# A loop over groups of four experts with eight places for 2 MB weight chunks, and first bias and scatter as fp32r high and low products

## The chip, the core and the metric

The kernel runs on one core of one Trainium2 chip. The metric is the device time of an execution in microseconds (us). An engine is named by its work: TensorE (PE in the profile; PEld is its weight load), VectorE (DVE), ScalarE (ACT), GpSimd (POOL) and SyncE (SP, which here only issues DMAs).

## What is computed

One decoder block on 256 tokens of width 1024 in float32: two token mixers, a residual sum, then a mixture of 32 experts of which each token uses four. The part that fills most of the time is the last:

```python
def moe(h, w_router, b_router, w1, b1, w2, b2):
    logits = hf @ w_router + b_router
    top_vals, top_idx = lax.top_k(logits, 4)
    gates = jax.nn.softmax(top_vals, axis=-1)
    combine = jnp.sum(one_hot(top_idx, 32) * gates[..., None], axis=1)
    for e in range(32):
        gu = hf @ w1[e] + b1[e]                       # 1024 x 2048
        g_ = jnp.minimum(gu[:, :1024], 7.0)
        u_ = jnp.clip(gu[:, 1024:], -7.0, 7.0)
        act = g_ * jax.nn.sigmoid(1.702 * g_) * (u_ + 1.0)
        out = out + combine[:, e:e + 1] * (act @ w2[e] + b2[e])   # 1024 x 1024
```

An expert has 8 MB of first and 4 MB of second weights, 403 MB for all 32 in the profile's units. All of them are read whatever the routing says. The output is `rmsnorm(x + moe(...))`.

## The kernel before

The first 180 us hold the mixers, the output projection and the routing. The dense weights of that part are split into an fp32r high and an fp32r low part (ScalarE copies with rounding, VectorE subtracts), and a product is three fp32r products: high by high, high by low, low by high (`three`, L993).

Each expert gets 64 slots for tokens (`SLOTS`). Experts go in pairs: TensorE gathers the tokens of a pair with one-hot matrices (`gather`, L1227) while it works on the pair before. Expert `e` then runs as `expert` (L1245) writes it out on TensorE: the first matrix (L1263, 64 matmul records into the banks GA and UA), in every first expert of a pair the transposes of the gate matrix (L1278), the gather of half a later pair (L1232), the transposes of the activation (L1287), the first bias of the next expert for UA (`bias1`, L1184 to L1189), the second matrix (L1307, 32 records into YT), the first bias for GA, and in every second expert the scatter of the pair (L1316): gate matrix by result, added in four banks YSUM that hold the residual. The second bias of all experts is one product per quarter of the output (L1272), placed in experts 0 to 3.

Between the two matrices the other engines work: VectorE clips (L942, L943), multiplies (L945, L949) and selects the next bias row (L841), ScalarE takes the sigmoid (L626) and copies the transposed activation (L633). Behind the second matrix ScalarE copies one half of YT (L638) and VectorE the other (L954) into `ys`, which the scatter reads. On ScalarE and VectorE the experts are a hardware loop over groups of four; on TensorE and SyncE all 32 are written out for the first round. Further rounds are there for an expert with more than 64 tokens; they don't run with these inputs.

Weights arrive as 192 chunks of 2 MB, six per expert (four of the first matrix, two of the second), all issued by SyncE in order (L348 to L354). There are ten places in SBUF. Chunk `c` goes to the place that has been free for longest, which is that of chunk `c`-10 from chunk 10 on. SyncE waits with each issue until the steps of that chunk are done (`chunks_used`, 2 steps per chunk, 12 per expert). The first ten wait for what lay there before, such as the split buffers (free at the last projection piece) or the residual's input. Place 0 (`o_masks`) covers the final norm's gain, so it is given up two experts ahead of the end; GpSimd loads the gain then (`gain_free`, L421). The wait of GpSimd for `piece_used` at L417 stands ahead of the loads of both biases.

## Time and profile before

| | before |
|---|---|
| time, median of 3 runs | 1122.57 us (1121.92 to 1122.87) |
| time of the profiled execution | 1122.16 us |
| its span | 1120.4 us |
| granted TensorE clock, mean | 0.999 of full speed |
| busy: TensorE / VectorE / ScalarE | 95% / 23% / 18% |
| chain that ended last | TensorE 72%, DMA 20%, VectorE 6% |
| read from HBM | 435.47 MB, 391 GB/s over the span |

The span runs from the first to the last instruction of the program. A row of the chain or of the timeline gives a start, a length and what ran. In a timeline, the bracket behind a row is the time for which the engine had been idle and what ended it. The chain is followed back from the last instruction, each time to what released it; a "DMA" piece in it starts at the issue and ends at the landing of the transfer.

### The profile page before, as it was taken

The numbers are of one execution on the slowest core, as the hardware profiler recorded it, in microseconds if no ns is written. First come the engines' busy times: TensorE is split into PE (matmuls) and PEld (weight loads), VectorE is DVE, ScalarE is ACT, GpSimd is POOL, SyncE is SP. The second block draws the span as 40 slices with busy tenths as digits, with TensorE's granted clock in tenths as the row PEclk, the third lists the DMA queues.
The fourth block names the chain that finished last, engine by engine and source line by source line (L and its number), as shares of the span: only waits on it lengthen the run. The fifth ranks groups of instructions, "written<-read, shape, count | busy, mean of one in ns | idle before, by whom it ended". The sixth has DMA issues, their size and how long they took to land.

```text
span 1120.4 us, 12179 instructions
## 1 busy us (share of the span) xinstructions
PE 1066.2 (95%) x5148; PEld 474.3 (42%) x5148; DVE 263.1 (23%) x595; ACT 199.7 (18%) x343; POOL 17.6 (2%) x26
## 2 busy tenths in 40 slices
PE   5999999999999999999999999999999999998996
PEld 5987776333333333333333333333333333332332
DVE  4866574111111111111111111111111111110112
ACT  5555643100100010001010010001000100010002
POOL 1100020000000000000000000000000000000000
PEclk9999999999999999999999999999999999999999
DMA  9954379999999999999999999999999999999993
GB/s 347 346 187 150 113 303 381 424 428 428 426 426 428 427 426 428 426 427 428 427 425 427 429 426 424 429 427 426 427 427 426 428 427 426 426 427 427 425 429 128
DMA packets 41732, 437.31 MB, mean 390 GB/s; under 512 B 4056, under 2 KB 5264, under 8 KB 16848
## 3 DMA queue, kind: packets, MB, share of 16 engines
q1 hardware_dynamic: 40288, 431.54, 92.3%
q0 software_dynamic: 1104, 4.75, 1.1%
q8 instruction: 42, 0.69, 0.3%
q10 hardware_dynamic: 288, 0.25, 0.1%
q14 instruction: 10, 0.08, 0.0%
HBM read 435.47 MB, written 2.11 MB: 391 GB/s over the span
## 4 chain that ended last, share of the span: by engine, by line
PE 72%; DMA 20%; DVE 6%; issue 1%; ACT 1%; DVEq 0%; SPq 0%; ACTq 0%
PE bank L1263 29%; DMA place<-in_w 19%; PE bank L1307 17%; PE bank L1189 5%; PE bank L996 4%; PE bank L997 4%; PE bank L998 4%; PE bank L1316 4%; PE bank L1287 2%; DVE r L949 1%; DVE r L945 1%; DVE r L943 1%; PE bank L1232 1%; DVE r L942 1%; DMA ring<-in_w_in 1%
## 5 line engine op out<-in xcount | busy, mean ns | idle before, releaser
L1263 PE MATMUL bank<-place,r 128*64 128x512 f32 x2048 | 449.2, 594 | 11.1 <-DMA place<-in_w 9.9
L1263 PEld LDWEIGHTS bank<-place,r 128*64 128x64 f32 x2048 | 143.2, 137 | 312.9 <-issue 291.3
L1307 PE MATMUL bank<-place,r 128*64 128x512 f32 x1024 | 226.8, 595 | 0.0
L942 DVE TENSOR_SCALAR r<-bank 128x512 f32<-128x512 f32 x32 | 22.1, 692 | 487.8 <-PE bank L1263 487.8
L1307 PEld LDWEIGHTS bank<-place,r 128*64 128x64 f32 x1024 | 70.7, 137 | 153.9 <-issue 153.9
L626 ACT ACTIVATE r<-r 128x512 f32<-128x512 f32 x32 | 20.2, 630 | 530.1 <-DVE r L942 530.1
L954 DVE COPY gffn<-bank 64x512 f32<-64x512 f32 x32 | 22.2, 694 | 277.8 <-PE bank L1307 277.8
L674 DVE TENSOR_TENSOR wl<-ring,wh 128x1024 fp32r<-128x1024 f32 (+1 forms) x52 | 64.1, 1241 | 46.4 <-ACT wh L462 45.7
L1189 PE MATMUL bank<-r 32*64 32x512 f32 x264 | 70.9, 613 | 0.0
L1232 PEld LDWEIGHTS bank<-r,hs 128*128 128x128 f32 x544 | 63.3, 192 | 14.4 <-issue 13.7
L1232 PE MATMUL bank<-r,hs 128*128 128x128 f32 x544 | 68.1, 278 | 0.0
L462 ACT ACTIVATE wh<-ring 128x1024 fp32r<-128x1024 f32 (+1 forms) x52 | 54.0, 1045 | 67.6 <-PE bank L998 65.0
L638 ACT ACTIVATE gffn<-bank 64x512 f32<-64x512 f32 x32 | 18.9, 589 | 237.8 <-PE bank L1307 237.8
L1316 PE MATMUL bank<-gffn,r 128*128 128x512 f32 x128 | 59.2, 605 | 0.0
L996 PE MATMUL bank<-wh,hTh 128*128 128x512 f32 x128 | 51.6, 403 | 0.4 <-DVE hTl L693 0.4
L997 PE MATMUL bank<-wl,hTh 128*128 128x512 f32 x128 | 50.0, 391 | 0.0
L998 PE MATMUL bank<-wh,hTl 128*128 128x512 f32 x128 | 50.0, 390 | 0.0
L1287 PE MATMUL bank<-cst,r 128*128 128x128 f32 x128 | 20.9, 286 | 23.6 <-DVE r L949 23.6
L1316 PEld LDWEIGHTS bank<-gffn,r 128*128 128x128 f32 x128 | 23.0, 189 | 35.9 <-issue 23.0
L996 PE MATMUL bank<-hTh,wh 128*128 128x256 f32 x88 | 25.9, 294 | 2.3 <-DVE hTl L683 2.3
L996 PEld LDWEIGHTS bank<-wh,hTh 128*128 128x128 f32 x128 | 24.0, 188 | 7.2 <-issue 1.5
L612 ACT ACTIVATE r<-bank 128x512 f32<-128x512 f32 x34 | 20.3, 597 | 35.0 <-PE bank L1232 35.0
(176 smaller groups left out, 593.2 us busy)
## 6 DMA issues: line engine op xcount, KB each, us to landing
place<-in_w SPq DMA_DIRECT2D x192, 2048.0 KB, 30.2
ring<-in_w_in SPq DMA_DIRECT2D x16, 1024.0 KB, 12.9
ring<-in_w_out SPq DMA_DIRECT2D x4, 1024.0 KB, 5.0
ring<-in_w_branch_pool SPq DMA_DIRECT2D x2, 1024.0 KB, 5.0
ring<-in_w_branch_attn SPq DMA_DIRECT2D x2, 1024.0 KB, 4.9
ring<-in_w_in SPq DMA_DIRECT2D x2, 768.0 KB, 10.2
xs<-in_x SPq DMA_DIRECT2D x2, 512.0 KB, 5.3
skew_dram<-row_dram POOLq DMA_DIRECT2D x1, 1024.0 KB, 8.2
```

Source lines behind the costliest of these rows:

```text
L462: nc.scalar.activation(piece_cols(wh[:, n % LOOK, :], n), ring_piece(n), ACT.Copy).then_inc(high_ready, 1)
L674: nc.vector.tensor_tensor(piece_cols(wl[:, n % LOOK, :], n), ring_piece(n), piece_cols(wh[:, n % LOOK, :], n).bitcast(f32), ALU.subtract)\
L942: nc.vector.tensor_scalar(gclip, GA[:, :], LIMIT, None, ALU.min).then_inc(gclip_ready, 1)
L996: mm(o, ah, bh, start=start and first_in_bank, stop=False, skip_group_check=True)
L997: mm(o, ah, bl, start=False, stop=False, skip_group_check=True)
L998: return mm(o, al, bh, start=False, stop=stop, skip_group_check=True)
L1189: mm(bk[part, :], sel[rows, :], b1s[rows, :], start=True, stop=False)
L1232: ins = mm(GATHER[:, k * P:(k + 1) * P], hs[:, b, d], pick[:, b, :], start=b == 0, stop=b == TB - 1)
L1263: ins = mm(bk[part, :], xgT[i // 2 % 2][:, k, own], w[:, c1:c1 + HALF], start=False, stop=k == KD - 1)
L1287: ins = nc.tensor.transpose(GA[:, c * P:(c + 1) * P], act[:, c * P:(c + 1) * P], ident)
L1307: ins = mm(YT[part, :], a_k, w[:, kk, c1:c1 + HALF], start=k == 0, stop=k == KD - 1)
L1316: mm(YSUM[2 * b + c][:, :], gT[:, b * P:(b + 1) * P], ys[:, c, :], start=False, stop=True, skip_group_check=True).then_inc(scattered, 1)
```

## The change

The weights' plan with ten places is kept for the first 24 chunks (four experts) only, and of these the last eight use eight different places: places 0 (`o_masks`) and 9 (`o_xs`) aren't refilled from chunk 16 on. The other 28 experts run on eight places. TensorE and SyncE pass through them in a hardware loop over seven groups of four experts, in which the counts that a wait needs are computed from the loop's register. With that, chunk 19 and all later ones wait for chunk `c`-8. The final gain's load waits for the last chunk in place 0, which is now chunk 10.

The first bias is loaded twice over (512 KB instead of 256 KB), ScalarE rounds it to fp32r (`bg`, `bu`), VectorE subtracts to form the low part in the rows of the second copy, and one fp32r product of 128 rows replaces the four records of `bias1`. `sel` becomes a block-diagonal matrix of fp32r ones.

The scatter becomes `three`: gates and results are each split into high (ScalarE) and low (VectorE), for both halves of YT. It is issued behind the next expert's first matrix instead of at the end of a pair's second expert, the last one behind all experts.

```diff
@@ -108,8 +108,10 @@
...
-        ys = gffn.rearrange("p (c n) -> p c n", c=2)
+        ysh = nc.alloc_sbuf_tensor_at("ysh", [P, D], f32r, offset=base + 4 * o_gffn)[:, :].rearrange("p (c n) -> p c n", c=2)
...
         pT = r1[:, 6912:7680].rearrange("p (r s) -> p r s", r=2)
...
-        b1s = r1[:, 2048:2560]
+        bg = at("bg", o1 + 2048, HALF, f32r)
         b2s = r1[0:2 * NE, 2560:3072]
 
 
         xgT = [r1[:, o:o + 1024].rearrange("p (k s) -> p k s", k=KD) for o in (3072, 4352)]
-        gT = r1[:, 4096:4352]
+        gTh = at("gTh", o1 + 4096, SEQ, f32r)
...
         gclip = r1[:, 5376:5888]
         act = r1[:, 5888:6400]
-        actT = r1[:, 6400:6912]
+        actT = gclip
+        assert o_xs - o_wr >= HALF
+        ysl = [at("ysl0", o1 + 6400, HALF, f32r), at("ysl1", o_wr, HALF, f32r)]
         parts = r1[:, 6400:6656]
...
-        sel = r1[:, 7168:7232]
+        sel = at("sel", o1 + 7552, P, f32r)
         iota_r = r1[:, 7232:7296]
@@ -179,6 +184,7 @@
...
+        b1s = rt[:, 464:1488].rearrange("p (i n) -> p i n", i=2)
@@ -197,6 +203,7 @@
...
+        bu = new("bu", HALF, f32r)
@@ -249,16 +256,18 @@
...
-        y_ready, y1_ready, scattered = sem("y_ready"), sem("y1_ready"), sem("scattered")
+        y_high, y_low, scattered = sem("y_high"), sem("y_low"), sem("scattered")
+        gT_low = sem("gT_low")
+        b1_high, b1_split = sem("b1_high"), sem("b1_split")
         iota_ready = sem("iota_ready")
...
 
...
         first = [
-            (o_masks, END - 2 * CHUNKS),
+            (o_masks, END - ERING),
             (o_bias + 3 * CHUNK, END),
             (o_bias, END),
             (o_gates, END),
@@ -267,7 +276,7 @@
...
-            (o_xs, END),
+            (o_xs, END - ERING),
@@ -281,12 +290,8 @@
...
-        last = {}
-        for c, p in enumerate(plan):
-            if first[p[0]][1] == END:
-                last[p[0]] = c
-        slots = [plan[c] for c in sorted(last.values())[:ERING]]
-        assert all(c <= END - ERING + n for n, c in enumerate(sorted(last.values())[:ERING]))
+        slots = plan[END - ERING:]
@@ -359,6 +364,9 @@
...
+            with sp.Fori(1, NE // GROUP) as g:
+                load_group(0, g)
@@ -415,7 +423,7 @@
...
-            pool.dma_start(b1s, b1).then_inc(b1_loaded, 16)
+            pool.dma_start(b1s, b1.rearrange("i p n -> p i n")).then_inc(b1_loaded, 16)
@@ -591,6 +599,9 @@
...
+            a.wait_ge(b1_loaded, 16)
+            nc.scalar.activation(bg, b1s[:, 0, :], ACT.Copy).then_inc(b1_high, 1)
+            nc.scalar.activation(bu, b1s[:, 1, :], ACT.Copy).then_inc(b1_high, 1)
@@ -626,7 +637,7 @@
...
-                            nc.scalar.activation(gT, YT[:, 0:SEQ], ACT.Copy).then_inc(gT_ready, 1)
+                            nc.scalar.activation(gTh, YT[:, 0:SEQ], ACT.Copy).then_inc(gT_ready, 1)
@@ -635,7 +646,9 @@
...
-                        nc.scalar.activation(ys[own, 0, :], YT[0:SLOTS, :], ACT.Copy).then_inc(y_ready, 1)
+                        for c in range(2):
+                            nc.scalar.activation(ysh[own, c, :], YT[c * SLOTS:(c + 1) * SLOTS, :], ACT.Copy)\
+                                .then_inc(y_high, 1)
@@ -838,12 +851,21 @@
...
-                nc.vector.tensor_copy(sel, fold[:, bass.ds(e, 1)].to_broadcast([P, SLOTS])).then_inc(sel_ready, 1)
+                for half in (slice(0, SLOTS), slice(SLOTS, 2 * SLOTS)):
+                    ins = nc.vector.tensor_copy(sel[half, half], fold[half, bass.ds(e, 1)].to_broadcast([SLOTS, SLOTS]))
+                ins.then_inc(sel_ready, 1)
...
             v.wait_ge(router_loaded, 48)
             nc.vector.tensor_tensor(wr, wr, gcol.unsqueeze(2).to_broadcast([P, KD, NE]), ALU.mult).then_inc(wr_ready, 1)
+            nc.vector.memset(sel[0:SLOTS, SLOTS:2 * SLOTS].bitcast(f32), 0.0)
+            nc.vector.memset(sel[SLOTS:2 * SLOTS, 0:SLOTS].bitcast(f32), 0.0)
             make_sel(0)
+            for i, t in enumerate((bg, bu)):
+                v.wait_ge(b1_high, i + 1)
+                for lo_rows in (slice(NE, 2 * NE), slice(3 * NE, 4 * NE)):
+                    nc.vector.tensor_tensor(t[lo_rows, :], b1s[lo_rows, i, :], t[lo_rows, :].bitcast(f32), ALU.subtract)\
+                        .then_inc(b1_split, 1)
 
@@ -948,10 +970,15 @@
...
-
-                        v.wait_ge(chunks_used, u * STEPS + STEPS)
+                        if i % 2 == 0:
+                            v.wait_ge(gT_ready, r * PAIRS + g * (GROUP // 2) + i // 2 + 1)
+                            nc.vector.tensor_tensor(gTl, YT[:, 0:SEQ], gTh.bitcast(f32), ALU.subtract).then_inc(gT_low, 1)
+
                         own = slice((i % 2) * SLOTS, (i % 2 + 1) * SLOTS)
-                        nc.vector.tensor_copy(ys[own, 1, :], YT[SLOTS:2 * SLOTS, :]).then_inc(y1_ready, 1)
+                        for c in range(2):
+                            v.wait_ge(y_high, 2 * u + c + 1)
+                            nc.vector.tensor_tensor(ysl[c][own, :], YT[c * SLOTS:(c + 1) * SLOTS, :],
+                                                    ysh[own, c, :].bitcast(f32), ALU.subtract).then_inc(y_low, 1)
 
@@ -1181,12 +1208,10 @@
...
-            def bias1(bk, q0):
-
-
-                for q, part in ((q0, lo), (q0 + 1, hi)):
-                    rows = slice(q * NE, (q + 1) * NE)
-                    mm(bk[part, :], sel[rows, :], b1s[rows, :], start=True, stop=False)
+            def bias1(bk, t):
+
+
+                mm(bk[:, :], sel, t, start=True, stop=False)
 
@@ -1205,13 +1230,13 @@
...
-            pe.wait_ge(b1_loaded, 16)
-            bias1(GA, 0)
+            pe.wait_ge(b1_split, 4)
...
             ins.then_inc(router_done, 1)
-            bias1(UA, 2)
@@ -1239,20 +1264,30 @@
...
-                    pe.wait_ge(chunk_loaded[i], (u4 - NE // GROUP) * (16 * TURNS) + 16 * (loads + c // ERING + 1))
+                    pe.wait_ge(chunk_loaded[i], u4 * (16 * TURNS) + 16 * (loads + c // ERING + 1 - TURNS))
                 return place[i]
+
+            def scatter(experts):
+
+                pe.wait_ge(y_low, 2 * experts)
+                for b in range(TB):
+                    t = slice(b * P, (b + 1) * P)
+                    for c in range(2):
+                        three(YSUM[2 * b + c][:, :], gTh[:, t], gTl[:, t], ysh[:, c, :], ysl[c],
+                              False, True).then_inc(scattered, 1)
 
...
                 for k in range(KD):
                     if i % 2 == 0 and k % 4 == 0:
-                        if written_out and e == 0 and k == 4:
@@ -1263,7 +1298,7 @@
...
-                if written_out and e < GROUP:
+                if written_out:
@@ -1271,6 +1306,8 @@
...
+                if late and i % 2 == 0 and not (written_out and i == 0):
+                    scatter(u)
@@ -1288,13 +1325,12 @@
...
-                bias1(UA, 2)
+                bias1(UA, bu)
...
                 if i % 2 == 0:
-                    pe.wait_ge(gT_ready, r * PAIRS + pair + 1)
+                    pe.wait_ge(gT_low, r * PAIRS + pair + 1)
                 else:
-                    pe.wait_ge(y_ready, u)
-                    pe.wait_ge(y1_ready, u)
@@ -1306,15 +1342,9 @@
...
-                bias1(GA, 0)
-                if i % 2:
-
-                    pe.wait_ge(y_ready, u + 1)
-                    pe.wait_ge(y1_ready, u + 1)
-                    for b in range(TB):
-                        for c in range(2):
-                            mm(YSUM[2 * b + c][:, :], gT[:, b * P:(b + 1) * P], ys[:, c, :],
-                               start=False, stop=True, skip_group_check=True).then_inc(scattered, 1)
+                bias1(GA, bg)
+                if i % 2 and not late:
+                    scatter(u + 1)
@@ -1323,8 +1353,12 @@
...
-            for e in range(NE):
-                expert(0, e // GROUP, e % GROUP)
+            for i in range(GROUP):
+                expert(0, 0, i)
+            with pe.Fori(1, NE // GROUP) as g:
+                for i in range(GROUP):
+                    expert(0, g, i)
@@ -1385,7 +1419,7 @@
...
-        "b1": b1[0].reshape(NE, 4, HALF).transpose(1, 0, 2).reshape(4 * NE, HALF), 
+        "b1": b1[0].reshape(NE, 4, HALF).transpose(1, 0, 2).repeat(2, axis=0).reshape(2, P, HALF),
```

## Rows read from the trace of the kernel before

**Rows 1.** The page, parts 1 and 4: busy shares, and the chain by engine.
```profile
PE 1066.2 (95%) x5148; PEld 474.3 (42%) x5148; DVE 263.1 (23%) x595; ACT 199.7 (18%) x343; POOL 17.6 (2%) x26
...
PE 72%; DMA 20%; DVE 6%; issue 1%; ACT 1%; DVEq 0%; SPq 0%; ACTq 0%
```
**Rows 2.** Busy time by stretch: engines, granted clock, DMA share, GB/s.
```profile
190.00:250.00 60.00, 58.84 (x292) 23.93 (x292) 10.25 (x31) 8.15 (x14) 0.00 (x0) 1.00 1.01 427
...
950.00:1050.00 100.00, 91.99 (x431) 32.85 (x431) 14.43 (x33) 10.58 (x17) 0.56 (x1) 1.00 1.01 427
```
**Rows 3.** The chain in order of time, around 800 us: start, us, what.
```profile
788.30 13.91 PE bank L1263 x64
...
806.76 7.04 PE bank L1307 x32
...
813.82 41.81 DMA place<-in_w
```
**Rows 4.** Timeline of TensorE ahead of the experts: start, us, what, forms.
```profile
175.77 0.39 PE L996 MATMUL bank<-wh,hTh 128*128 128x512 f32 x1
176.00 0.39 PE L997 MATMUL bank<-wl,hTh 128*128 128x512 f32 x1
```
**Rows 5.** The chain in order of time, experts 1 and 2.
```profile
222.34 13.88 PE bank L1263 x64
...
240.79 7.02 PE bank L1307 x32
...
248.82 3.63 PE bank L1316 x8
252.45 13.88 PE bank L1263 x64
266.33 1.05 PE bank L1272 x2
...
267.75 1.79 PE bank L1232 x16
```
**Rows 6.** Timeline of ScalarE between expert 1's matrices.
```profile
239.83 0.60 ACT L633 ACTIVATE r<-bank 128x512 f32<-128x512 f32 x1
```
**Rows 7.** Waits of TensorE for the activation: us in total, times, longest.
```profile
PE bank L1287 <- DVE r L949: 23.6, 28, 0.9
```
**Rows 8.** Landings of chunks issued at 180.0, 236.3 (its row behind) and 262.9 us.
```profile
DMA to landing us min/median/max: 7.7/7.7/7.7
...
L334 SPq DMA_DIRECT2D place<-in_w x1: 328/328/328, 236.3 to 236.3; - x1
...
DMA to landing us min/median/max: 16.5/16.5/16.5
...
DMA to landing us min/median/max: 14.4/14.4/14.4
```
**Rows 9.** Timeline of GpSimd: the final gain's load.
```profile
1003.99 0.56 POOL L422 DMA_DIRECT2D gfin<-in_final_norm  x1 [841.76 <-PE bank L1263]
```
**Rows 10.** Timeline of ScalarE and VectorE ahead of the experts.
```profile
178.74 0.63 ACT L443 ACTIVATE hs<-xs 128x512 f32<-128x512 f32 x1 [6.93 <-DVE xs L854]
...
178.01 2.73 DVE L854 TENSOR_TENSOR xs<-bank,xs 128x512 f32<-128x512 f32 x4 [5.73 <-PE bank L998]
...
186.16 0.41 DVE L877 SCALAR_TENSOR_TENSOR r<-bank,stat,br 128x32 f32<-128x32 f32 x2 [0.42 <-PE bank L1212]
```
**Rows 11.** DMA issues between 161 and 162 us: KB each, us to landing.
```profile
r<-in_b POOLq DMA_DIRECT2D x1, 256.0 KB, 9.0
r<-in_b POOLq DMA_DIRECT2D x1, 128.0 KB, 10.5
```
**Rows 12.** Timeline behind the last expert's second matrix.
```profile
1109.13 0.59 ACT L638 ACTIVATE gffn<-bank 64x512 f32<-64x512 f32 x1 [7.43 <-PE bank L1307]
...
1110.51 1.28 ACT L454 ACT_TABLE_LOAD   x1 [0.80 <-issue]
```
**Rows 13.** Timeline of VectorE across its loop's back edge.
```profile
304.52 0.69 DVE L954 COPY gffn<-bank 64x512 f32<-64x512 f32 x1 [8.68 <-PE bank L1307]
305.26 0.98 DVE L934 TENSOR_SCALAR r<-r,r 128x64 f32<-128x64 f32 x4
```

More of the change, by code:

```diff
@@ L110, in hybrid_block @@
         fold = cst[:, K_FOLD:K_FOLD + NE + 1]
+        o_gffn = top[0]
         gffn = new("gffn", D)
-        ys = gffn.rearrange("p (c n) -> p c n", c=2)
+        ysh = nc.alloc_sbuf_tensor_at("ysh", [P, D], f32r, offset=base + 4 * o_gffn)[:, :].rearrange("p (c n) -> p c n", c=2)
+        o_wr = top[0]
         wr = new("wr", KD * NE).rearrange("p (k e) -> p k e", k=KD)
@@ L145, in hybrid_block @@
         table = r1[0:BUCKETS, 6400:6400 + NH]
-        b1s = r1[:, 2048:2560]
+        bg = at("bg", o1 + 2048, HALF, f32r)
         b2s = r1[0:2 * NE, 2560:3072]
         xgT = [r1[:, o:o + 1024].rearrange("p (k s) -> p k s", k=KD) for o in (3072, 4352)]
-        gT = r1[:, 4096:4352]
+        gTh = at("gTh", o1 + 4096, SEQ, f32r)
+        gTl = at("gTl", o1 + 7296, SEQ, f32r)
         gclip = r1[:, 5376:5888]
         act = r1[:, 5888:6400]
-        actT = r1[:, 6400:6912]
+        actT = gclip
+        assert o_xs - o_wr >= HALF
+        ysl = [at("ysl0", o1 + 6400, HALF, f32r), at("ysl1", o_wr, HALF, f32r)]
         parts = r1[:, 6400:6656]
         combT = r1[0:2 * NE, 6912:7168]
-        sel = r1[:, 7168:7232]
+        sel = at("sel", o1 + 7552, P, f32r)
         iota_r = r1[:, 7232:7296]
@@ L251, in hybrid_block @@
         actT_done, actT_ready = sem("actT_done"), sem("actT_ready")
-        y_ready, y1_ready, scattered = sem("y_ready"), sem("y1_ready"), sem("scattered")
+        y_high, y_low, scattered = sem("y_high"), sem("y_low"), sem("scattered")
+        gT_low = sem("gT_low")
+        b1_high, b1_split = sem("b1_high"), sem("b1_split")
         iota_ready = sem("iota_ready")
         out_saved = sem("out_saved")
-        END = NE * CHUNKS
+        END = GROUP * CHUNKS
         first = [
-            (o_masks, END - 2 * CHUNKS),
+            (o_masks, END - ERING),
             (o_bias + 3 * CHUNK, END),
@@ L283, in hybrid_block @@
             free.append(c)
-        last = {}
-        for c, p in enumerate(plan):
-            if first[p[0]][1] == END:
-                last[p[0]] = c
-        slots = [plan[c] for c in sorted(last.values())[:ERING]]
-        assert all(c <= END - ERING + n for n, c in enumerate(sorted(last.values())[:ERING]))
+        slots = plan[END - ERING:]
+        assert len({p[0] for p in slots}) == ERING
         gain_free = 2 * (1 + max(c for c, p in enumerate(plan) if first[p[0]][0] == o_masks))
@@ L1248, in expert @@
                 written_out = isinstance(g, int)
+                late = isinstance(r, int)
                 pair = g * (GROUP // 2) + i // 2
                 own = slice((i % 2) * SLOTS, (i % 2 + 1) * SLOTS)
-                own_chunk = (e if written_out else i) * CHUNKS
+                own_chunk = i * CHUNKS
                 for k in range(KD):
                     if i % 2 == 0 and k % 4 == 0:
-                        if written_out and e == 0 and k == 4:
+                        if written_out and i == 0 and k == 4:
                             gather(1)
@@ L1290, in expert @@
                 pe.wait_ge(sel_ready, u + 2)
-                bias1(UA, 2)
+                bias1(UA, bu)
                 if i % 2 == 0:
-                    pe.wait_ge(gT_ready, r * PAIRS + pair + 1)
+                    pe.wait_ge(gT_low, r * PAIRS + pair + 1)
                 else:
-                    pe.wait_ge(y_ready, u)
-                    pe.wait_ge(y1_ready, u)
+                    pe.wait_ge(y_low, 2 * u)
                 pe.wait_ge(actT_ready, u + 1)
@@ L1308, in expert @@
                     ins.then_inc(chunks_used, 1)
-                bias1(GA, 0)
-                if i % 2:
-                    pe.wait_ge(y_ready, u + 1)
-                    pe.wait_ge(y1_ready, u + 1)
-                    for b in range(TB):
-                        for c in range(2):
-                            mm(YSUM[2 * b + c][:, :], gT[:, b * P:(b + 1) * P], ys[:, c, :],
-                               start=False, stop=True, skip_group_check=True).then_inc(scattered, 1)
+                bias1(GA, bg)
+                if i % 2 and not late:
+                    scatter(u + 1)
             pe.wait_ge(pick_ready, 1)
@@ L1325, in _ @@
             ins.then_inc(combT_done, 1)
-            for e in range(NE):
-                expert(0, e // GROUP, e % GROUP)
+            for i in range(GROUP):
[3 more added lines that the diff above has]
+                    expert(0, g, i)
+            scatter(NE)
             pe.wait_ge(count_ready, 1)
```

## The prediction

> **What bounds the kernel now.** I read the page first. TensorE is busy for 95% of the span and stands in 72% of the chain that ended last, DMA in 20% [rows 1]. Such shares can't say which of two nearly full resources sets the end. The stage table can: at 190 us as at 1050 us the DMA share is 1.01 and the rate 427 GB/s, with TensorE 98% busy in the one stretch and 92% in the other [rows 2]. The ten stretches between 190 and 1095 us all show 1.00 or 1.01; the weight stream never pauses there. The chain in order of time shows it from the other side [rows 3]. Until 813.8 us it is TensorE work, 13.9 us for an expert's first matrix and 7.0 us for the second. From there on it goes back over transfers of about 42 us, and the first matrix waits for the chunk that has just landed. TensorE began with chunks in hand, ate its lead, and lives on what lands. So the end is where the stream ends, plus what follows the last chunks. TensorE's speed counts only where it decides when the stream may go on, or behind the last chunk.
>
> **Prices on TensorE.** An fp32r product of 512 columns is recorded with 0.39 us, but the next starts 0.23 us later [rows 4]. The records overlap, so 0.23 is the price. The scatter becomes 12 of them, 2.7 us for the 3.63 us of before [rows 5], 0.9 us less per pair of experts. A first-bias group takes 1.00 us (from the end of the second matrix at 240.79+7.02 to the scatter at 248.82 [rows 5]) and becomes one product, 0.23 us. Of an expert's two groups the one ahead of the second matrix can't give 0.77: ScalarE's copy of the transposed activation ends at 239.83+0.60=240.43 and the matrix starts at 240.79 [rows 5, 6], so some 0.3 us are to be had before the copy is the later one. The group behind the second matrix gives all of 0.77. The scatter moves to where TensorE waits for VectorE's activation, 0.8 us each time [rows 7], and fills that wait in the even experts.
>
> Per pair before: 2 x (13.9 + 3.6 between the matrices + 1.0 + 7.0 + 1.0) + 3.6 = 56.6 us. After, odd expert: 13.9 + 3.6 + 0.7 (the copy) + 7.0 + 0.2 = 25.4; even: 13.9 + 2.7 + 0.4 + 2.0 (transposes, gather) + 0.7 + 0.7 + 7.0 + 0.2 = 27.6; together 53.0, thus 3.6 us less per pair, 58 us over 16 pairs. Twelve chunks of 2.10 MB at 427 GB/s take 58.9 us. The saving is worth nothing once the lead is gone, which it now is at about 450 us; from there TensorE waits 2.9 us per expert.
>
> **What becomes of the stream.** Chunks are counted from 0, each 2.10/427 = 4.9 us. Up to chunk 18 all ten places are refilled as before. Chunk 19 was issued at 236.3 us, when expert 1's first matrix had freed chunk 9's place (222.34+13.88=236.22), and landed 16.5 us later, at 252.8, right behind the chunks ahead of it [rows 5, 8]. Now it waits for chunk 11, the end of expert 1's second matrix, 240.79+7.02=247.8 us. That comes earlier by 0.4 us (start, below), by 0.2+0.8 (expert 0's groups) and by 0.3, so at 246.1. A chunk issued onto an idle stream took 7.7 us to land (that of 180.0 us) [rows 8]; it lands at about 254.0, 1.2 us late. Chunks 20 to 23 wait for places that expert 2's first matrix frees. It ran from 252.45; now it starts at 252.45-0.4-1.0-1.1-3.6 = 246.3, since the scatter is no longer ahead of it, and they are in time. Chunk 24, the first of the loop, waits for chunk 16, the first half of expert 2's second matrix: 246.3+13.9+1.05 (second bias) +2.7 (scatter) +2.2 (gate transposes and gather) [rows 5] +1.3 (activation transposes and copy) +3.6 = 271.0, landing at 278.8 at the earliest. It landed at 262.9+14.4=277.3 [rows 8], would land at 278.5 with the 1.2 us, so 0.3 more is lost. After that each place comes free sooner than the stream needs it. I charge 1.5 us. An issue with a computed address on SyncE is not in the trace: it costs between nothing (from chunk 25 on it stands ahead of a full queue) and 1 us (three issues of 0.33 us); I take 0.3, near the lower end, as it counts at chunk 24 alone. Eight places hold 39 us of stream and TensorE's longest stretch without freeing one is some 10 us, so later the queue doesn't run dry. A queue 16.5 us deep gave the same rate as one of 42 us [rows 2, 3, 8].
>
> The final gain's load (0.52 MB, 1.2 us of stream) was issued at 1004.0 us [rows 9], in the full stream. Now its place is done after chunk 10, and the load goes at about 243 us, ahead of the hole before chunk 19. It costs nothing there, and the stream ends 1.2 us sooner. If the hole isn't there, the cost has only moved.
>
> **Start.** The two bias groups ahead of expert 0 save 1.5 us of TensorE, but VectorE's routing chain is the later one soon: its first step had waited only 0.42 us for TensorE [rows 10]. I take -0.4. The added copies (2 x 0.6 on ScalarE) and subtractions (4 x 0.7 on VectorE) lie in idle time of 6.9 and 5.7 us [rows 10], if the first bias has landed. GpSimd issued it at 161.1 us and 256 KB took 9.0 us [rows 11]; the second bias is queued behind it, and is needed only behind expert 0's first matrix. With 512 KB it takes between 9.6 us (0.26 MB more at the full rate) and 18 us (all of it doubled). I take 12 to 13 us, an estimate nearer to the lower end, as only the bytes double and not the start-up: landing by 174, done by 177, ahead of VectorE's next work at 178.0. At 18 us it lands at 179 and pushes the start by up to 3 us.
>
> **Tail.** 0.3 us less ahead of the last second matrix. Behind it ScalarE copies one half at 1109.13 and starts its table load at 1110.51, 1.38 us later [rows 12]. With two copies 0.5 us apart, load and squares come 0.5 us later. The scatter, ready at +2.0 us after both subtractions, has its first quarter at +2.9, ahead of the squares at +3.3. So +0.5.
>
> **Sum.** +1.5 +0.3 -1.2 -0.3 +0.5 = +0.8 us on the profiled execution, 1122.16 us for a span of 1120.4 (the start's -0.4 is in the 1.5). The median of the runs is 0.4 us above that execution; 1122.57+0.8 = 1123.4 us.
>
> **The rivals.**
> (A) As summed: 1123.4, own range 1121.5 to 1125.0. Chance 0.55.
> (B) The first bias lands late. For: the 128 KB load next to it took 10.5 us [rows 11]. Against: it may take 13 us before anything waits. Each us at the start moves chunk 19 and the end by one: up to 3 us, 1126.4. Chance 0.12.
> (C) TensorE's loop makes TensorE the bound, the slower side. The body of four experts holds over a thousand instructions and some 14 waits per expert on computed values. VectorE's loop passes its back edge in 0.05 us (304.52+0.69 to 305.26) [rows 13], but its body is small. TensorE has 4 x 2.9 = 11.6 us in hand per group: the loop decides only from there, or from 2.9 us per expert. At 3 us per expert the end is some 15 us later (1139); at 12 us at each of six back edges, some 5 us (1129). Chance 0.12, counted at 1129. The Trainium skill (Runtime: NRT & Kernel Launch, Instruction fetch mechanics) states that a taken branch to a page outside the fetched window waits for a DMA fetch of that page. By that rule each back edge would show one exposed fetch. The trace of before has no such branch on TensorE; priced by the slowest small load there, 10.5 us [rows 11], it would still fit under 11.6.
> (D) An fp32r product of the scatter costs its recorded 0.39 us: 4.7 us for twelve, and chunk 24 comes 2.0 us later. Against: in [rows 4] the weights change with each product too. 1125.4, chance 0.05.
> (E) No stall: the places come free just in time, and only the earlier gain load and the tail count. 1121.9, chance 0.11.
> (F) TensorE was the bound after all, as its 72% of the chain would have it: the 58 us come out, 1065. Against: the DMA share of 1.01 from 190 us. Chance 0.02.
> (G) The stream runs dry by 1 us in each of the loop's seven turns: 1130. Chance 0.03.
>
> **Range and chances.** Faster or slower means by over 0.2% (2.2 us), about what a measurement of this kernel can tell from no change. Within it lie (E), and (A) but for its upper end: same 0.62. Slower has (B), (C), (D), (G) and that end: 0.35. Faster is (F) and a little of (E): 0.03. The range is 1121.0 to 1127.0; it leaves out (C), (G), (F) and the worst of (B).
>
> **What would show it.** DMA share 1.00 from 190 us on but for a hole of about 1.5 us near 250; chunk 24 landing 1.5 to 2 us later than before; the chain on transfers from about 450 us; a pair of experts at 53 us before that; the second matrix 0.7 us behind the transposes; squares 3.3 us behind the last matrix. Wrong if TensorE waits over 3 us per expert in its loop, if there are holes in the stream later than 300 us, or if ScalarE waits for the first bias past 176 us.

## The result and the profile after

The median of 14 runs is 1120.13 us (1117.79 to 1122.36); in the same rounds the kernel before took 1122.57 us (1120.41 to 1123.68). The ratio is 0.9977 (95% interval 0.9970 to 0.9984): 2.4 us faster, just beyond the 0.2% that a measurement can tell, and 3.3 us below the forecast. The time lies under the lower end of the range. The profiled execution took 1120.49 us for a span of 1118.7, against 1122.16 for 1120.4 before.

The page of the kernel after, its parts 1, 3 and 4:

```profile
PE 1019.7 (91%) x5014; PEld 499.6 (45%) x5014; DVE 300.9 (27%) x682; ACT 220.2 (20%) x377; POOL 17.9 (2%) x26
...
q8 instruction: 18, 0.29, 0.1%
...
PE 59%; DMA 37%; DVE 2%; issue 1%; ACT 1%; SPq 0%; DVEq 0%; ACTq 0%
```

Beside [rows 1], TensorE has 46 us less work and the chain has moved from TensorE to DMA, 20% to 37%. The middle line plays no part in the prediction. It is a DMA queue that carries nothing but instructions, 18 packets of together 0.29 MB, thus 16 KB each; such a packet is called a block below. The same line of the page of the kernel before:

```profile
q8 instruction: 42, 0.69, 0.3%
```

Stages of the kernel after: stretch, its length, busy time of TensorE, its weight load, VectorE, ScalarE and GpSimd, granted clock, DMA share, GB/s.

```profile
245.00:250.00 5.00, 5.00 (x25) 1.64 (x23) 2.29 (x7) 1.18 (x2) 0.00 (x0) 1.00 0.92 331
250.00:255.00 5.00, 5.00 (x26) 1.70 (x24) 0.72 (x5) 0.00 (x0) 0.00 (x0) 1.00 0.97 406
255.00:260.00 5.00, 5.00 (x26) 1.73 (x24) 0.00 (x0) 0.00 (x0) 0.00 (x0) 1.00 0.99 400
...
235.00:285.00 50.00, 48.95 (x236) 21.11 (x234) 10.74 (x25) 6.24 (x11) 0.56 (x1) 1.00 0.99 409
...
950.00:1050.00 100.00, 90.22 (x439) 37.84 (x439) 18.27 (x42) 13.24 (x22) 0.00 (x0) 1.00 1.01 428
```

The stream is full but for the predicted hole near 250 us [rows 2]. Over 235 to 285 us it moves 409 GB/s where before it moved 428: 19 x 50 = 0.95 MB or 2.2 us are missing, and the 0.52 MB of the final gain are inside, 1.2 us more. By this count the weights behind it are 3.4 us late. The landings give more. The row of chunk 24, the first of the loop, in the kernel after:

```profile
L339 SPq DMA_DIRECT2D place<-in_w x1: 353/353/353, 272.4 to 272.4; - x1
...
DMA to landing us min/median/max: 9.6/9.6/9.6
```

It lands at 282.0 us and landed at 277.3 [rows 8], 4.7 us later. Of that 0.6 is a shift between the two traces, as chunk 17, ahead of the hole, lands 0.6 us later too. The other 4.1 come in two steps: 2.5 us are lost up to chunk 23, and 1.6 at chunk 24 itself.

The chain of the kernel after in order of time, from expert 6 on:

```profile
355.06 13.88 PE bank L1298 x64
...
400.82 7.09 PE bank L1343 x32
408.34 13.88 PE bank L1298 x64
...
443.12 30.07 DMA place<-in_w
...
826.27 3.65 PE bank L1298 x16
...
885.11 3.65 PE bank L1298 x16
...
1002.78 3.65 PE bank L1298 x16
...
1051.82 3.68 PE bank L1298 x16
...
1091.03 3.68 PE bank L1298 x16
```

A pair of experts takes 408.34-355.06 = 53.3 us for the 56.6 of before, and from 443 us on the chain stands on transfers. Each row from 826 us on is the start on a chunk that has just landed. The first three are 12 and 24 chunks apart, 58.84 and 117.67 us, thus 4.90 us per chunk; the last two are 10 and 8 chunks further, 49.04 and 39.21 us, again 4.90. No landing is late. In the chain of the kernel before the distances, of 12 chunks each, aren't even:

```profile
855.67 3.68 PE bank L1263 x16
...
914.52 3.68 PE bank L1263 x16
...
973.35 3.68 PE bank L1263 x16
...
1033.43 3.68 PE bank L1263 x16
...
1093.83 3.68 PE bank L1263 x16
```

58.85, 58.83, 60.08, 60.40. The third has the gain's load in it, 1.25 us. The fourth has 1.5 us that no step of the prediction knew of. Its place can be seen in the timeline of TensorE before:

```profile
1084.18 2.37 PE L1263 MATMUL bank<-place,r 128*64 128x512 f32 x10 [0.80 <-DMA place<-in_w]
```

TensorE waits for a chunk at 1084 us, though the stream was full. At 1082.0 us the instruction queue had moved a block. Such late landings stand at 406.5, 628.7, 850.9 and 1084.1 us, each 1.4 us late (1.5 with the chunks beside it) and each 2.1 us behind a block. The blocks come once per 28 to 29 us, and every eighth has such a landing behind it. The kernel after fetches a block at 404.7 us and then none until TensorE has left the loop: its last two come at 1110.7 and 1113.8 us, behind the weights.

**The balance between the two traces.** Chunk 24 lands 4.7 us later in the trace after. Chunk 189 is begun at 1091.03 and was begun at 1093.83, 2.8 us earlier. So between them 7.5 us are gained, 1.25 by the gain load and 6.2 by something that the sum didn't hold; four late landings of 1.5 us would be that much. From there to the end of the last matrix it takes 1106.09-1091.03 = 15.06 us for 15.27 before, and behind it 12.6 us (of 1118.7) for 11.3. In all -2.8-0.2+1.3 = -1.7 us, the difference of the spans. The medians differ by 2.4, since the profiled execution lies 0.4 us above its median after and 0.4 below it before.

### The profile page after: what moved, and what is told of

Same layout as the page of the kernel before. It is cut to its first block, busy times and chain, and to the rows that moved or that the text cites. A ratio compares the mean times of both kernels' runs of the same rounds, so it can differ in the third digit from the quotient of the medians.

```text
span 1118.7 us, 12754 instructions
## 1 busy us (share of the span) xinstructions
PE 1019.7 (91%) x5014; PEld 499.6 (45%) x5014; DVE 300.9 (27%) x682; ACT 220.2 (20%) x377; POOL 17.9 (2%) x26
## 4 chain that ended last, share of the span: by engine, by line
PE 59%; DMA 37%; DVE 2%; issue 1%; ACT 1%; SPq 0%; DVEq 0%; ACTq 0%
DMA place<-in_w 36%; PE bank L1298 21%; PE bank L1343 13%; PE bank L1023 6%; PE bank L1025 5%; PE bank L1024 5%; PE bank L1257 3%; PE bank L1214 1%; DMA ring<-in_w_in 1%; PE bank L1324 1%; PE bank L1307 0%; PE bank L1315 0%; PE bank L1013 0%; PE bank L1149 0%; DVE hs L886 0%
## 5 line engine op out<-in xcount | busy, mean ns | idle before, releaser
L1298 PE MATMUL bank<-place,r 128*64 128x512 f32 x2048 | 458.5, 597 | 48.0 <-DMA place<-in_w 45.5
L1298 PEld LDWEIGHTS bank<-place,r 128*64 128x64 f32 x2048 | 141.4, 137 | 344.1 <-issue 271.1
L1343 PE MATMUL bank<-place,r 128*64 128x512 f32 x1024 | 226.8, 595 | 16.9 <-issue 15.3
L1343 PEld LDWEIGHTS bank<-place,r 128*64 128x64 f32 x1024 | 84.7, 137 | 140.7 <-issue 139.9
L980 DVE TENSOR_TENSOR ysl<-bank,ysh 64x512 fp32r<-64x512 f32 x64 | 44.1, 688 | 300.0 <-ACT ysh L650 299.0
L650 ACT ACTIVATE ysh<-bank 64x512 fp32r<-64x512 f32 x64 | 37.8, 591 | 231.9 <-PE bank L1343 231.2
L1023 PE MATMUL bank<-ysh,gTh 128*128 128x512 f32 x64 | 27.4, 427 | 1.7 <-DVE ysl L980 1.7
L1025 PEld LDWEIGHTS bank<-wh,hTl 128*128 128x128 f32 x128 | 24.0, 188 | 5.2
L1024 PEld LDWEIGHTS bank<-wl,hTh 128*128 128x128 f32 x128 | 24.1, 188 | 4.5
```

The lines of the kernel that those rows point to most:

```text
L650: nc.scalar.activation(ysh[own, c, :], YT[c * SLOTS:(c + 1) * SLOTS, :], ACT.Copy)\
L980: nc.vector.tensor_tensor(ysl[c][own, :], YT[c * SLOTS:(c + 1) * SLOTS, :], ysh[own, c, :].bitcast(f32), ALU.subtract).then_inc(y_low, 1)
L1023: mm(o, ah, bh, start=start and first_in_bank, stop=False, skip_group_check=True)
L1024: mm(o, ah, bl, start=False, stop=False, skip_group_check=True)
L1025: return mm(o, al, bh, start=False, stop=stop, skip_group_check=True)
L1298: ins = mm(bk[part, :], xgT[i // 2 % 2][:, k, own], w[:, c1:c1 + HALF], start=False, stop=k == KD - 1)
```

## The experiments

Three theories of the 6.2 us stood against each other; their letters are this section's own. **F**: blocks of TensorE's instructions share the DMA engines with the weights and delay them, and the loop has no more of them. **P**: the places, that is eight of them and computed issues, run better than ten. **A**: the shorter work on TensorE. All runs below were timed in 5 rounds, with the kernel before beside them (medians 1122.31 us for the first four and 1122.49 for the others). The last two columns are from the trace of one execution each: when chunk 24 lands, and how long it takes from there to the start on chunk 189. Without a late landing it would be 809.1 us, 165 chunks at the 117.67/24 = 4.903 us of the kernel after; a star marks the kernels that have the gain's load, 1.2 us, inside that time.

| kernel | median us (range) | ratio to before, 95% | blocks | chunk 24 lands | from there to chunk 189 |
|---|---|---|---|---|---|
| before | 1122.57 (1120.41-1123.68) | 1 | 42 | 277.3 | 816.5 * |
| after | 1120.13 (1117.79-1122.36) | 0.9977 (0.9970-0.9984) | 18 | 282.0 | 809.1 |
| TensorE written out | 1124.57 (1123.28-1127.14) | 1.0031 (1.0019-1.0043) | 41 | 280.1 | 814.3 |
| arithmetic alone | 1122.48 (1120.89-1123.69) | 1.0002 (0.9993-1.0011) | 41 | 277.6 | 815.0 * |
| loop alone | 1122.54 (1121.70-1123.67) | 1.0006 (0.9997-1.0015) | 18 | 284.4 | 809.3 |
| two groups ahead | 1119.01 (1118.28-1119.29) | 0.9973 (0.9963-0.9984) | 22 | 277.5 | 811.9 * |
| loop body of 8 | 1123.73 (1121.28-1125.48) | 1.0012 (1.0003-1.0021) | 46 | 277.7 | 816.6 * |
| filler in the tail | 1119.96 (1117.63-1120.78) | 0.9977 (0.9968-0.9986) | 18 | 279.5 | 809.1 |
| both | 1118.23 (1118.02-1118.79) | 0.9964 (0.9950-0.9977) | 22 | 277.2 | 811.9 * |
| gain load late | 1120.90 (1120.20-1121.81) | 0.9986 (0.9977-0.9995) | 18 | 281.2 | 810.4 * |

The last column sorts the kernels by their blocks. Beside the gain's load the kernels with 18 blocks lose 0.0 to 0.3 us there, those with 22 lose 1.6, and those with 41 to 46 lose 4.7 to 6.2, with a loop and without, with eight places and with ten, with the old arithmetic and the new.

**TensorE written out.** The kernel after, with its places and SyncE's loop kept; only TensorE's experts are written out again.

```diff
...
-            for i in range(GROUP):
-                expert(0, 0, i)
-            with pe.Fori(1, NE // GROUP) as g:
-                for i in range(GROUP):
-                    expert(0, g, i)
+            for e in range(NE):
+                expert(0, e // GROUP, e % GROUP)
```

> The changed kernel, with TensorE's 28 looped experts written out as constants; SyncE's loop, eight places and the arithmetic stay. Theory F (fetch): the weight stream got faster because TensorE's instructions are no longer fetched; the fetch queue of the written-out kernel had 42 blocks, the loop's 18, and every eighth fetch of before (404.3, 626.5, 848.7, 1082.0 us) stands 2 us ahead of a landing that is 1.4 us late. So about 40 blocks again, late landings again, the last first-matrix chunk some 5 us later than at 1091.0, and the time 5 us above the changed kernel's 1120.1, at 1125. Theory P (places): eight places instead of ten keep the DMA engines closer together. So no change, 1120. Theory A (arithmetic): TensorE's shorter work disturbs the stream less. So no change either, 1120.

It is 4.4 us slower than the kernel after by the medians (6 by the ratios), about what F expected. The line of its page:

```profile
q8 instruction: 41, 0.67, 0.2%
```

Its chain in order of time, the rows on the same chunks as above:

```profile
827.88 3.65 PE bank L1299 x16
...
887.54 3.65 PE bank L1299 x16
...
1005.52 3.65 PE bank L1299 x16
...
1054.78 3.68 PE bank L1299 x16
...
1094.33 3.68 PE bank L1299 x16
```

Against the chain after the lag is 1.6, 2.4, 2.7, 3.0 and 3.3 us: it grows through the loop's time, with the same issues and the same places. Chunk 24 had landed 1.9 us earlier here, so from there to chunk 189 the blocks cost 5.2 us. This tells F from P and A. The loss isn't as regular as in the kernel before: it comes behind five of every eight blocks, 0.1 to 0.7 us each, but over eight blocks it is again 1.5 us.

**Arithmetic alone.** The kernel before with the fp32r first bias and scatter and the scatter's new place; ten places, everything written out, the gain's load late.

```diff
-        b1s = r1[:, 2048:2560]
+        bg = at("bg", o1 + 2048, HALF, f32r)
```

(and the other arithmetic lines of the change's diff).

> The fp32r bias and scatter alone: all experts written out on TensorE and SyncE, ten places, final gain loaded late as before. Theory F: the stream of before with its fetches and no hole near 250 us; the last first-matrix chunk lands at 1093 to 1094 us as before; the tail of the changed kernel is 1.3 us longer than that of before, so 1123.5. Theory P: the same stream as before as well. Theory A: the stream runs as in the changed kernel and has no hole: 1116.

No difference from the kernel before can be measured. TensorE's 46 us less are worth nothing, so A falls. The start on chunk 189, at 1092.62 us, is 1.2 us earlier than before, and from there to the end it takes 28.1 us for 26.6, which takes the gain back. The 1.2 us are one late landing less (1.5 us, of which chunk 24 had lost 0.3 already). Late landings stand here at 406.3, 638.3 and 875.2 us, behind blocks at 404.2, 636.2 and 873.1, with what the chunks around them lose 1.5 us each. The eighth block after these comes at 1111.8 us, when the stream has ended. The blocks lie somewhat further apart here, eight of them in 232.0 and 236.9 us for 222.2 twice before. That would follow from TensorE waiting for chunks from an earlier time on.

**Loop alone.** The kernel before with the loops and the places of the change, and its old arithmetic.

```diff
...
-            (o_masks, END - 2 * CHUNKS),
+            (o_masks, END - ERING),
...
+            with sp.Fori(1, NE // GROUP) as g:
+                load_group(0, g)
```

> The loop and the eight places alone, on the kernel before: fp32 bias and scatter in their old places. The hole ahead of chunks 19 and 24 is wider, since TensorE frees their places later (247.8 and 274.6 us): about 5 us lost there. Theory F: some 5.6 us back from the missing fetches and 1.2 us from the early load of the final gain, so 1.6 us faster than before, 1121. Theory P: the same, as the eight places are here too. Theory A: nothing comes back but the 1.2 us, so 1126.5.

It is not faster either; 1.6 us had been expected. The stages near 250 us say why:

```profile
245.00:250.00 5.00, 5.00 (x21) 1.56 (x18) 1.98 (x8) 0.59 (x1) 0.38 (x1) 1.00 0.70 236
250.00:255.00 5.00, 5.00 (x18) 1.70 (x19) 0.34 (x3) 0.00 (x0) 0.00 (x0) 1.00 0.89 370
255.00:260.00 5.00, 5.00 (x26) 1.72 (x24) 0.00 (x0) 0.00 (x0) 0.00 (x0) 1.00 0.59 177
```

With the old arithmetic the places come free later, and chunk 24 is 7.1 us late instead of 4.7. That takes back what the fetches and the gain load give, 7.2 us: the start on chunk 189, at 1093.73 us, is only 0.1 us earlier than before. So neither half of the change is worth anything alone. In these traces the shorter TensorE work pays by making the hole smaller, and the loop pays where the hole is small.

**Two groups ahead.** The kernel after, with the plan of ten places for the first eight experts, written out, and six turns of the loop. The hole should go, since by then enough chunks are loaded.

```diff
...
-        END = GROUP * CHUNKS
+        END = 2 * GROUP * CHUNKS
...
-            with sp.Fori(1, NE // GROUP) as g:
+            with sp.Fori(2, NE // GROUP) as g:
```

> The changed kernel with two groups of four experts written out and ten places for the first 40 chunks, then a loop of six turns on eight places. TensorE's lead over the stream has shrunk by then, so the hole near 250 us (3.5 us late at chunk 24 against the start of the stream) goes; the final gain's load falls into the full stream again (1.2 us), and four more fetches cost 1 us. All theories: 1.3 us faster than the changed kernel, 1118.8, and the first-matrix chunk of the last expert lands at 1089.8. If no hole was lost there, the time stays at 1120.

Stages of this kernel:

```profile
245.00:250.00 5.00, 5.00 (x25) 1.65 (x23) 2.75 (x9) 1.18 (x2) 0.00 (x0) 1.00 1.01 429
250.00:255.00 5.00, 5.00 (x26) 1.67 (x24) 0.26 (x2) 0.00 (x0) 0.00 (x0) 1.00 1.02 433
```

The hole is gone and the median is 1.1 us lower, close to what was expected, though the two intervals overlap. Chunk 24 lands 4.5 us earlier than in the kernel after, the start on chunk 189 (1089.42 us) is only 1.6 us earlier. The difference of 2.9 us is the gain's load, in the full stream again (1.3 us, at chunk 37), and 1.5 us behind the blocks at 378, 404 and 432 us, when this kernel is still in its loop's first turn or ahead of it.

**Loop body of 8.** The kernel with two groups ahead, but TensorE's loop runs three turns of eight experts. Issues, places and matmuls are the same; the body is twice as long.

```diff
-            with pe.Fori(2, NE // GROUP) as g:
-                for i in range(GROUP):
-                    expert(0, g, i)
+            with pe.Fori(1, NE // GROUP // 2) as h:
+                for g in (2 * h, 2 * h + 1):
+                    for i in range(GROUP):
+                        expert(0, g, i)
```

> The kernel with two groups written out (1119.0 us), but TensorE's loop makes three turns over eight experts instead of six over four; everything else is the same. Theory F: what counts is whether the body stays in TensorE's instruction buffer. Eight experts are some 2170 instructions or 139 KB. The Trainium skill (Runtime: NRT & Kernel Launch, Instruction fetch mechanics) gives 128 KiB, 2048 instructions for TensorE; by that page this body doesn't fit, and the fetches go on to the end: 40 blocks instead of 22. From the runs alone: written out, 41 blocks against 18 made the last first-matrix chunk 3.3 us later (1094.3 against 1091.0), so here 1092 to 1093 instead of 1089.4, and 1122 us. If the body is kept all the same, nothing changes, 1119. A wait at the back edge would show as a gap on TensorE at the two jumps; it fits in the 2.9 us that TensorE has in hand per expert.

4.7 us slower than the kernel that it is made from (3 us had been expected). It is a loop, and still at least as many blocks come as with everything written out, up to the end:

```profile
q8 instruction: 46, 0.75, 0.3%
```

Its chain in order of time:

```profile
945.65 3.65 PE bank L1299 x16
...
1006.03 3.65 PE bank L1299 x16
...
1094.29 3.68 PE bank L1299 x16
```

The chain of the kernel with two groups ahead, on the last three of these chunks:

```profile
942.32 3.65 PE bank L1299 x16
...
1001.17 3.65 PE bank L1299 x16
...
1089.42 3.68 PE bank L1299 x16
```

The first three rows are 60.38 and 88.26 us apart; in the other kernel the distances are 58.85 and 88.25. So the loss comes as single late landings, here 1.5 us between 945.65 and 1006.03, and the lag of 3.3 us at its first row grows to 4.9.

Could it be the loop's back edge that costs the time, and not the blocks? TensorE does wait at it, as the timeline of this kernel shows at the first one (the second has 1.72 us), with three blocks fetched within 9.2 us there:

```profile
636.44 12.31 PE L1299 MATMUL bank<-place,r 128*64 128x512 f32 x48 [2.03 <-issue]
649.89 3.65 PE L1299 MATMUL bank<-place,r 128*64 128x512 f32 x16 [1.15 <-DMA place<-in_w]
```

But it then waits 1.15 us more for a chunk, so that wait lay in time that it had in hand. With this F is shown from two sides, by a written-out program with the change's places and by a loop that is too long.

**Filler in the tail.** The kernel after with eight unused products ahead of the last scatter, so that TensorE isn't idle there.

```diff
+            for _ in range(8):
+                mm(GATHER[:, :], sel, bg, start=True, stop=True)
             scatter(NE)
```

> The changed kernel with eight more fp32r products into the idle gather bank between the last bias product and the last scatter, where TensorE waited 1.7 us; their result isn't read. In the changed kernel the granted clock is 0.50 from 1108.5 to 1111.9 us and the scatter's products start 0.43 us apart instead of 0.23. Theory K (clock): the idle 1.7 us ahead of the scatter cost the clock. So the clock stays 1.00, the products start 0.23 us apart, the squares run through behind the table load, and the span ends 0.9 to 1.0 us sooner behind the second matrix: 11.7 us instead of 12.6, 1119.2. Rival: the chip lowers the clock at this point whatever TensorE does; no change, 12.6 us.

Stages at the end of the kernel after:

```profile
1107.00:1108.00 1.00, 0.00 (x0) 0.00 (x0) 0.97 (x2) 0.81 (x2) 0.00 (x0) 1.00 0.00 0
1108.00:1109.00 1.00, 0.80 (x3) 0.66 (x4) 0.15 (x1) 0.99 (x2) 0.00 (x0) 0.77 0.03 8
1109.00:1110.00 1.00, 1.00 (x4) 0.81 (x3) 0.00 (x0) 0.37 (x2) 0.00 (x0) 0.50 0.03 8
```

A stage of the scatter in this kernel:

```profile
1107.00:1108.00 1.00, 1.00 (x6) 0.80 (x6) 0.00 (x0) 1.00 (x4) 0.00 (x0) 1.00 0.09 25
```

In the kernel after TensorE waits 1.7 us for the low parts and its granted clock then falls to 0.50 (1.2 GHz); the scatter's products start 0.43 us apart. With the filler the clock stays at 1.00 and they start 0.23 us apart. Yet what lies behind the last second matrix takes 12.17 us, more than the 11.7 expected, for 12.62 after, and the medians differ by 0.2 us, less than they spread. The clock doesn't fall each time without the filler: it stayed at 1.00 until TensorE was done in the profiles with two groups ahead (12.10 us) and with TensorE written out (12.11). So the filler isn't shown to do anything. The profiled execution of this kernel, 1117.63 us, is the fastest of its eleven, so its span says nothing of the filler either.

**Both.** Two groups ahead and the filler, together.

> Two groups written out, and the eight products ahead of the last scatter. If both reasons hold, their gains add: the last first-matrix chunk at 1089.4 as with two groups, 11.7 us behind the second matrix, 1118.0 us, 0.4% less than before.

1118.23 us, the fastest of all: 4.3 us or 0.36% under the kernel before, 0.8 us under the kernel with two groups alone, whose interval it overlaps. Behind the last second matrix it takes 12.16 us, not the 11.7 expected and no less than with two groups alone, so of the two gains only the first is seen.

**Gain load late.** The kernel after, with the gain's load at its old point in the program's end.

```diff
-        gain_free = 2 * (1 + max(c for c, p in enumerate(plan) if first[p[0]][0] == o_masks))
+        gain_free = 342
```

> The changed kernel, but the final gain is loaded at the old point, behind the 171st chunk. If its load of 0.52 MB was free in the hole near 250 us, as I summed it, the stream now loses 1.2 us near 1005 us and gains nothing near 250: 1121.3, with the last first-matrix chunk at 1092.3. Rival: near 250 it wasn't free either (chunk 20 took 5.5 us there instead of 4.9), and the move only shifts the cost: 1120.1 and 1091.0.

0.8 us slower than the kernel after, of the load's 1.2, with intervals that overlap. Stages near 250 us:

```profile
245.00:250.00 5.00, 5.00 (x24) 1.59 (x21) 2.56 (x8) 1.18 (x2) 0.00 (x0) 1.00 0.63 213
250.00:255.00 5.00, 5.00 (x26) 1.72 (x24) 0.45 (x3) 0.00 (x0) 0.00 (x0) 1.00 1.00 426
255.00:260.00 5.00, 5.00 (x26) 1.58 (x22) 0.00 (x0) 0.00 (x0) 0.00 (x0) 1.00 1.01 433
```

The first stretch has 213 GB/s for the 331 of the kernel after: 118 x 5 = 0.59 MB less, about the load's own 0.52. It lay in time in which nothing else was queued. Late, it costs 1.28 us between 1002 and 1052 us. At chunk 189 (1091.59 us) 0.6 of it is left, because chunk 24 lands 0.8 us earlier here; half of that is a shift of the traces. What the load costs in the hole can't be told from two traces: profiles of the same plan of places differ by over 1 us at chunk 24.

## Why the prediction was wrong, step by step

**The bound.** Right: the DMA share is 1.00 or 1.01 outside the hole, the chain stands on transfers from 443 us (forecast about 450), and 46 us less work on TensorE are worth nothing by themselves (arithmetic alone). Rival (F) of the prediction, 1065 us, falls.

**Prices on TensorE.** Right. A pair takes 53.3 us for the 53.0 worked out. The scatter stands where TensorE would have waited, and its products start 0.23 us apart, as read off [rows 4] (timeline of TensorE after):

```profile
262.62 0.39 PE L1024 MATMUL bank<-ysl,gTh 128*128 128x512 f32 x1
262.85 0.40 PE L1025 MATMUL bank<-ysh,gTl 128*128 128x512 f32 x1
263.09 0.39 PE L1023 MATMUL bank<-ysh,gTh 128*128 128x512 f32 x1
```

Rival (D), 0.39 us each, falls.

**Start.** Right: expert 0 begins 0.4 us earlier against the landing of chunk 0. The first bias landed at 175.1 us for the 174 worked out, and VectorE began its next work at 178.7 instead of 178.0, 0.5 of which is the trace's start; rival (B) falls.

**What becomes of the stream: the step that failed.** It said that the only things that change the stream are the hole and the gain's load, and otherwise moved on 4.9 us per chunk in both kernels. The even rate of [rows 2] seemed to say that nothing else rode on the stream. But in the kernel before blocks of TensorE's instructions did, 42 in all and one per 28 to 29 us, and some of them made chunks land 1.5 us late. The loop takes 24 of them away. That was worth 6.2 us in the balance of the traces. From chunk 24 to chunk 189 it is 5.2 us by the kernel with TensorE written out and 4.7 by the loop body of 8; in the medians of these pairs it is 4.4 and 4.7. With the -6.2 in it the sum of +0.8 becomes -5.4. The hole gives back 2.9 and the tail 0.9 (both below), which makes -1.6 for the -1.7 between the two traces. Rival (C) looked at the very same mechanism and asked only what the loop costs, not what the written-out program costs.

**The hole.** Right in place and in what opens it, too small in size: 1.8 us forecast, 4.7 at chunk 24, with 0.6 of the trace's start and the gain's load in it. Chunk 19 was issued at 247.0 us for the 246.1 worked out, and 0.5 of that is the trace's start. The row of SyncE's timeline shows it, with the eleven issues behind it:

```profile
247.02 51.39 SPq L339 DMA_DIRECT2D place<-in_w  x12
```

The loss ahead of chunk 19 was 1.5 us for the 1.2 forecast. Two larger losses were missed, besides 0.3 us at chunk 23. Chunk 20 was said to be in time and landed 0.6 us later still, 5.5 us behind chunk 19 instead of 4.9; it took 5.7 to 5.9 in the three other traces with this plan of places. And chunk 24 lost 1.6 us for the 0.3 forecast. But a block was fetched 0.1 us before its issue, and with the filler and with the late gain load, which have the same plan of places, a loss of 1.3 and 1.5 us stands at chunk 23 instead, 4.5 us behind a block. So this part may be a block's and not the hole's; the traces don't separate the two. That a queue of hardly one chunk runs at less than the full rate isn't shown: after, it moved 406 and 400 GB/s from 250 to 260 us, but with the late gain load, at the same issues, 426 and 433. The loop alone shows how steep the hole is, 7.1 us from places that come free some us later. Rival (E), no stall, falls, and so does (G): there is no hole later.

**The gain's load.** Right in kind: the kernel with the late load gives 0.8 us in the medians, with overlapping intervals, and 0.6 at chunk 189, for the 1.2 forecast.

**Rival (C), the loop on TensorE.** It falls. The last matrix of expert 7, above, ends at 400.82+7.09 = 407.91 us and the next expert starts at 408.34, across the back edge; inside the body the same step takes as long (expert 6's ends at 375.11+7.09 = 382.20, and 382.63 is the next start). No block is fetched between 404.7 and 1110.7 us, thus at none of the six back edges. The Trainium skill (Runtime: NRT & Kernel Launch, Instruction fetch mechanics) gives blocks of 16 KiB, which the 18 packets of 0.29 MB agree with, and 128 KiB as TensorE's instruction memory. With TensorE written out a block comes per 29.7 us, so four experts (117.7 us) are 4.0 blocks or 65 KB and eight are 130 KB; the loops have waits on computed values besides, and 139 KB were counted for the body of eight. The body of four is kept and that of eight isn't, which agrees too. The Trainium skill's sentence in that section that "there's no instruction cache that benefits from spatial locality" does not agree with six back edges without a fetch, nor does the rule on taken branches that the prediction draws on. Only the body of eight has blocks fetched at its back edges, and waits of 2.03 and 1.72 us there. Here the measurement decides.

**Tail.** -0.3 ahead of the last matrix and +0.5 behind it were forecast, together +0.2; measured are -0.2 and +1.3, together +1.1. Where the clock stays up the +1.3 is +0.8. The table load comes 1.4 us behind the last matrix as before, not 0.5 us later as the step had it. The scatter's first product starts 2.1 us behind the matrix (forecast 2.0). The squares start 3.1 us behind it where the clock stays up (two groups ahead; forecast 3.3, before 2.8) and 3.55 after, and then the first two go at the pace of the scatter's quarters: 0.69 us apart at the full clock and 1.28 after, where before they were 0.57 apart. Up to the end of ScalarE's last row this makes +0.45 us at the full clock, close to the +0.5, and +1.7 at the low one. So the fall of the clock is what the step lacked; the output behind it takes 4.7 to 5.4 us in these three traces, which was not followed. These are the tail's rows of ScalarE after, beside [rows 12]:

```profile
1107.51 1.28 ACT L462 ACT_TABLE_LOAD   x1 [0.19 <-issue]
...
1109.64 0.60 ACT L451 ACTIVATE hs<-bank 128x512 f32<-128x512 f32 x1 [0.63 <-PE bank L1025]
...
1110.92 0.60 ACT L451 ACTIVATE hs<-bank 128x512 f32<-128x512 f32 x1 [0.59 <-PE bank L1025]
```

**What stays open.** How a block makes a chunk land late, and why in the kernel before only every eighth is felt, was not tried; that it depends on which of the 16 DMA engines carries it and what that engine has in hand is only a guess. What is regular is the sum, 1.5 us over eight blocks in the kernel before, with TensorE written out and with the arithmetic alone; what is paid depends on how many such rounds fall into the time of the stream. What decides whether the clock falls in the tail was not settled either. And each kernel has one trace only, so differences between traces are less sure than the medians: at chunk 24 the same plan of places gave 279.5 to 282.0 us.

## What to carry to other kernels

When a kernel lives on a full weight stream, look for everything that rides on it, TensorE's own instructions too: the page's instruction queue says how many blocks there are, and the distances between landings in the chain, which should all be equal, say what they cost. A loop whose body stays in the engine's memory removes them, one that is too long doesn't, and neither is worth its price if the smaller set of places opens a hole in the stream at the loop's start. So move the switch to the loop to where enough is loaded ahead, as the version with two groups does: its trace has no hole, though in the medians its 1.1 us are not clear of the spread.

## What the runs showed of the hardware

- Blocks of 16 KB on the instruction queue, 0.3% of the DMA time in all, made 2 MB chunks on a full stream land late: 1.5 us for every eight blocks, in one landing (before) or in several (TensorE written out). 23 and 24 blocks more cost 4.4 and 4.7 us of 1120 in the medians.
- TensorE ran seven turns of a loop of four experts, some 65 KB, with 18 blocks fetched in the whole program and 0.43 us between experts at a back edge as elsewhere. Three turns over eight experts, 130 to 139 KB, took 46 blocks, and TensorE waited 2.03 and 1.72 us at the back edges.
- When the stream had run dry before a 2 MB chunk, the chunk behind it landed 5.5 to 5.9 us later in four traces, where a full queue gives one per 4.9 us.
- Behind a wait of 1.7 us TensorE's granted clock fell to 0.50 for 3.4 us in the profile after and not in others of the same code there; in the two profiles with filler products it stayed at 1.00 until TensorE was done.
